# A two-layer decoder trunk on eight cores: the attention bias of all heads in the idle norm buffer instead of two per-head buffers

## Chip, cores and metric

One Trainium2 chip, all 8 of its cores. Each core runs the same program on its own data (one prompt sequence of 2048 positions and 16 sample sequences of 4); no core talks to another. The metric is the device time of one launch, in microseconds, taken on the slowest core.

## What is computed

The reference is one inference step of a decoder trunk of two layers, model width 1024:

```python
h = RMSNorm_pre(x)
x_r, q, k, v, g = split(h @ W_in)
A = RG_LRU(causal_conv4(x_r))                       # recurrent branch
B = band_attention(q, k, v, window=128)             # 8 query heads, 2 kv heads
x = x + RMSNorm_post((sigmoid(g_A)*(A @ W_A) + sigmoid(g_B)*(B @ W_B)) @ W_out)
u = causal_conv3(RMSNorm_pre2(x) @ W_up)
x = x + RMSNorm_post2((gelu(u_gate) * u_val) @ W_down)
```

Inside the attention, for each head and each block of 128 queries against 256 keys:

```python
s = q @ k.T * HEAD_DIM**-0.5 + rel_bias[bucket(distance)]   # -inf outside of the band
m = max(max(s), sink)
p = exp(s - m);  p = p / (sum(p) + exp(sink - m));  o = p @ v
```

The bias is a table of 8 heads x 128 queries x 256 keys. It depends on the distance alone, so it is the same for every block, pass and layer: 128 partitions x 8 x 256 floats, one megabyte.

## The kernel before

**Passes and slots.** The prompt is cut into four passes of 512 positions. The pairs of pass and layer are run in the order `MIX` (line 38): (0,0), (1,0), (0,1), (1,1), (2,0), (3,0), (2,1), (3,1). Slot s (0 to 8) runs the mixer of `MIX[s]` beside the feed-forward net (FFN) of `MIX[s-1]`, interleaved, so that TensorE has matmuls of the one while the other's elementwise steps run. The sample group rides along with pass 0, in the slots whose mixer or FFN has pass 0.

**The order.** `ORDER` is a hand-written list of words for each slot; every engine's program goes through it and does its part of each word. An engine works its part strictly in this order. The words that matter here: `up:j` (32 up projections, 16 matmuls each, with convolution and gelu behind them), `upend` (the last of these), `down:i` (8 down projections of 32 matmuls), `ats:w` (scores of wave w), `ate:w` (exponentials), `att:w` (transposes), `ato:w` (probabilities times values), `gl:i` and `ga:i` (gates with the two branches' output projections), `n1` and `n2` (the two halves of a norm), `out:i`. In all slots from 1 to 7 the attention waves come behind `upend`, between the last down projections and the first gates.

**A wave** w, from 0 to 7, is one head for the four blocks of 128 queries of the pass; wave 8 is the sample group. TensorE puts the four score blocks into two PSUM banks (line 800). VectorE adds the negated bias and takes the row's minimum with the negated sink in one instruction for each block (lines 1481 and following, `ats`), and gives each bank back after two blocks. ScalarE takes the exponentials (line 1166, `ate`), VectorE the reciprocals and the scaling (lines 1489, 1495), TensorE transposes (line 822), ScalarE copies the result to `PT` (lines 1185, 1187), TensorE multiplies with the values (line 844), ScalarE puts the result in place of the queries (line 1197).

**PSUM.** Seven banks go round among all of TensorE's products in the order of the program. The next product, of whatever kind, takes the bank that was given out seven turns ago and waits until that one has been emptied. A score bank that VectorE has not read holds up a gate's or a value product. In the trace's rows such a wait of TensorE stands as `<- DVE stt L1481`.

**The bias before.** In slot 0, SP loads the table into `bload` (word `bl`), VectorE negates it (`negb`, line 1570), and SP stores it to an HBM tensor `nbias`. From there ScalarE's queue loads one head at a time, 128 KB, into one of two buffers `biasp[w % 2]`. The first two loads stand at the word `bias2` (line 1241), every other one behind the exponentials of the wave two before it (line 1171), across the slots' ends too:

```python
s2, w2 = (s, w + 2) if w < 6 else (s + 1, w - 6)
if w < 8 and s2 < 8:
    e.dma_start(out=biasp[w2 % 2][:], in_=nbias[:, w2, :]).then_inc(bp_in[w2 % 2].tick(s2, w2), 16)
```

VectorE waits for it in front of the first block of each wave (`dve.wait_ge(bp_in[w % 2].at(s, w))`). That makes 64 loads in all.

**The normed input.** `h[0]` and `h[1]`, each 128 x 8 x 512 bf16 (1 MB over all partitions), hold the normed input of passes of even and odd number. In a slot the mixer reads `h[p % 2]` of its own pass and the FFN the other one. The FFN's buffer is filled at `n2:O` near the start of the slot, read by the up projections, last by `up:31`, and written again at the slot's end by `n2:D` or `n2:I`, behind all the waves.

**Weights.** 640 tiles of 128 x 2048, read as float32 and written as bf16 (`wslot<-...`), go through a ring of 7, fed by GpSimd's software queue: a tile is asked for when TensorE has finished the one 7 before it (line 1594). One up or down tile serves 16 matmuls of 512 columns.

**SP** carries the input, spill and state traffic: `xin` loads, `xspill` and output stores, state stores of the sample slots (`usc`) and copies of the K/V caches (`cache`). Its program waits in order, like an engine's.

Of the kernel before, what the change touches and what calls it, by code (L numbers as in the profile page):

```python
# [138 lines left out]
def norm_source(s):  # L139

    if s == 0:
# [148 lines left out]
def program(nc, sg, banks, counting):  # L290
# [51 lines left out]
    def keep(name, shape, dt=F32):  # L342
        nbytes = int(np.prod(shape[1:])) * (2 if dt == BF16 else 4)
        off = cur[0]
        cur[0] += (nbytes + 31) // 32 * 32
        return mk(name, shape, dt, off)
# [8 lines left out]
    vsn = keep("vsn", [64, 256], BF16)  # L355
    biasp = [keep("biasp%d" % i, [128, 256]) for i in range(2)]
    convhist = [keep("convhist%d" % l, [128, NCH, 3]) for l in range(DEPTH)]
# [10 lines left out]
    xs = keep("xs", [128, NCH, NS])  # L368
    h = [keep("h%d" % i, [128, NCH, TP], BF16) for i in range(2)]
    hs = keep("hs", [128, NCH, NS], BF16)  # L370
# [57 lines left out]
    xin.append(mk("xin1", [128, 4, TP], F32, RA + 16384))  # L428
    bload = mk("bload", [128, 8, 256], F32, RA)
    idload = mk("idload", [128, 128], F32, RA + 8192)  # L430
# [10 lines left out]
    nbias_st = sg.sig("nbias_st", 16)  # L441
    bp_in = [sg.sig("bp_in%d" % i, 16) for i in range(2)]
    const_ok = sg.sig("const_ok")
# [150 lines left out]
    def unit(s, w, i):  # L594

        if w == 8:
            return 192, ((0, 128), (128, 64))
        if mixer_of(s)[0] == 0 and i == 0:
            return 128, ((0, 128),)
        return 256, ((0, 128), (128, 128))  # L600

    def two(s, g):
# [321 lines left out]
    def scalar_program(e):  # L924
# [235 lines left out]
        def ate(s, w):  # L1160
            n = wave[s, w]
            tables(EXPS)
            for i in range(4):
                nk, kb = unit(s, w, i)
                act.wait_ge(banks.emptied("S", n, i // 2))
                r = e.activation(out=Sb[n % 2][:, i, 0:1 + nk], in_=Sb[n % 2][:, i, 0:1 + nk], func=AF.Exp,  # L1166
                                 bias=stt[n % 2][:, i:i + 1], scale=-1.0, accum_out=stt[n % 2][:, 4 + i:5 + i])
            r.then_inc(exp_ok.tick(n), 1)
            s2, w2 = (s, w + 2) if w < 6 else (s + 1, w - 6)
            if w < 8 and s2 < 8:  # L1170
                e.dma_start(out=biasp[w2 % 2][:], in_=nbias[:, w2, :]).then_inc(bp_in[w2 % 2].tick(s2, w2), 16)

# [64 lines left out]

        def bias2(s):
            act.wait_ge(nbias_st.at())
            for w in range(2):  # L1240
                e.dma_start(out=biasp[w][:], in_=nbias[:, w, :]).then_inc(bp_in[w].tick(0, w), 16)

        def consts(s):
# [3 lines left out]
            for l in range(DEPTH):  # L1247
# [4 lines left out]

        do = {"consts": consts, "bias2": bias2, "i1": i1, "nst": nst, "n1": n1, "kvk": kvk, "kvv": kvv, "q": q, "xr": xr, "up": up, "usc": usc, "usg": usg, "upend": upend, "down": down,
              "cast": cast, "gate": gate, "lexpa": lexpa, "lexpm": lexpm, "ls0": ls0, "ls1": ls1, "ls2": ls2,
# [15 lines left out]
    def vector_program(e):  # L1270
# [35 lines left out]
        def n2(s, kind, sn):  # L1306
            p, l, nm, ns, gp, (gn, gl_), smp = norm_info(kind, sn)
            if kind == "I" and sn == -1:
                dve.wait_ge(small_in.at())
            dve.wait_ge(rstd_ok.at(kind, sn, 2))  # L1310
            for c in range(NCH):
# [142 lines left out]
        def ats(s, w):  # L1454
# [16 lines left out]
            for i in range(4):  # L1471
                nk, kb = unit(s, w, i)
                t = full("S", n, i // 2)
                if w < 8:
                    dve.wait_ge(bp_in[w % 2].at(s, w))
                    bias, sk = (biasp[w % 2][:, 128:256] if nk == 128 else biasp[w % 2][:]), sinks[l][:, w:w + 1]
                else:
                    dve.wait_ge(bs_ok.at(s))
                    bias, sk = biass[:, i, :], sinks[l][:, 8 + i // 2:9 + i // 2]
# [88 lines left out]
        def negb(s):  # L1568
            dve.wait_ge(bias_in.at())
            e.tensor_scalar(bload[:], bload[:], -1.0, None, ALU.mult).then_inc(negb_ok.tick(), 1)  # L1570

# [195 lines left out]
    def sync_program(e):  # L1767
        sp = Eng(e, sg)

        def two_of(t, c2):  # L1770
# [123 lines left out]
        def upend(s):  # L1894
            p, l = ffn_of(s)
            if p == NPASS - 1:
                sp.wait_ge(pf_ok.at(s, 31, 1))
                e.dma_start(out=o_pf[l], in_=pfst[:].rearrange("p j v k -> p (j v k)")).then_inc(pf_out.tick(l), 16)

        def bl(s):  # L1900
            sp.wait_ge(banks.filled.at("xr", s, 0))
            e.dma_start(out=bload[:].rearrange("p h k -> p (h k)"), in_=biasp_d).then_inc(bias_in.tick(), 16)

        def negb(s):
            sp.wait_ge(negb_ok.at())
            e.dma_start(out=nbias, in_=bload[:]).then_inc(nbias_st.tick(), 16)

# [163 lines left out]
```

## Time and profile before

| what | value |
|---|---|
| time, median of 3 runs | 2692.55 us |
| lowest, highest | 2674.51, 2882.81 us |
| profiled execution, span of the slowest core | 2673.9 us |
| spans of the 8 cores | 2650.5 to 2673.9 us |
| TensorE matmuls busy | 2471.8 us, 92% |
| VectorE, ScalarE, GpSimd busy | 68%, 59%, 26% |
| read from HBM, written | 734.70 MB, 46.56 MB |

The span runs from the first to the last instruction of a core; the time of a launch has a little around it (the lowest time shown is the profiled span plus 0.6 us). The busy shares are averages over stages of different kinds: in the up and down stages TensorE runs nearly without a gap, and the gaps lie mostly in the attention stretches and at the norms. Rows with an arrow `<-` name what an engine waited for.

### The profile page before, as it was taken

What the parts mean: (1) busy time and instruction counts of PE and PEld (TensorE: products, weight loads), DVE (VectorE), ACT (ScalarE), POOL (GpSimd) and SP (SyncE); (2) the same over time, 40 slices, a digit from 0 to 9 for tenths busy, and PEclk for the clock granted to TensorE, in tenths of its full rate; (3) what the DMA queues carried; (4) which work ended last, traced back from release to release, by engine and by line L of the source; (5) the groups of instructions that cost most, each with busy time, mean ns of one, the idle gap of its engine ahead of it and who ended that gap; (6) DMA issues with size and microseconds to landing.
All of it is one profiled execution on the core that took longest, in us unless ns stands there. A gap on an engine that the chain in (4) does not pass through costs nothing.

```text
span 2673.9 us, 46599 instructions; the slowest of 8 cores (2650.5 to 2673.9 us)
## 1 busy us (share of the span) xinstructions
PE 2471.8 (92%) x14241; PEld 1206.8 (45%) x14512; DVE 1830.5 (68%) x3262; ACT 1577.3 (59%) x2681; POOL 693.0 (26%) x1260
## 2 busy tenths in 40 slices
PE   6889999999978999989999899999999999998897
PEld 3455445444434554544444444444444444444343
DVE  5756777658865577755878458874887558874891
ACT  5745548555674554865558455684558555683551
POOL 2312652112232166211322123211222113211130
PEclk9899999999989999999999999999999999999898
DMA  9899888999868888899998899899998999889796
GB/s 200 138 153 186 149 152 145 181 173 159 139 125 186 160 143 162 138 197 193 163 173 155 175 195 164 151 183 186 173 173 146 193 188 169 145 166 183 141 151 141
DMA packets 132162, 440.66 MB, mean 165 GB/s; under 512 B 15824, under 2 KB 30544, under 8 KB 131408
## 3 DMA queue, kind: packets, MB, share of 16 engines
q0 software_dynamic: 92160, 335.59, 76.9%
q1 hardware_dynamic: 29392, 92.72, 11.4%
q10 hardware_dynamic: 10368, 9.35, 1.7%
q8 instruction: 125, 2.05, 0.3%
q14 instruction: 117, 0.96, 0.2%
HBM read 734.70 MB, written 46.56 MB: 292 GB/s over the span
## 4 chain that ended last, share of the span: by engine, by line
PE 65%; DMA 13%; ACT 7%; issue 6%; DVE 5%; POOL 3%; ACTq 0%; DVEq 0%; SPq 0%; POOLq 0%
PE ps L628 60%; DMA wslot<-wup_r 5%; DMA biasp<-nbias 3%; DMA xin<-xp 3%; DMA wslot<-win_r 2%; PE ps L644 1%; ACT L932 1%; POOL cvs L1690 1%; ACT Sb L1166 1%; PE ps L772 1%; POOL tmps L1688 1%; DMA xin<-xspill 1%; DVE Sb L1481 1%; ACT rr L1131 1%; PE ps L822 1%
## 5 line engine op out<-in xcount | busy, mean ns | idle before, releaser
L628 PE MATMUL ps<-h,wslot 128*128 128x512 bf16 x6103 | 1421.5, 384 | 47.9 <-DMA wslot<-wup_r 13.3
L628 PEld LDWEIGHTS ps<-h,wslot 128*128 128x128 bf16 x6272 | 605.0, 99 | 748.4 <-issue 81.2
L1341 DVE SCALAR_TENSOR_TENSOR cvr<-ps,smalls,cvr 128x512 f32<-128x512 f32 x1024 | 700.6, 744 | 154.0 <-ACT cvr L1048 152.4
L1048 ACT ACTIVATE cvr<-ps,smalls 128x512 f32<-128x512 f32 x512 | 395.4, 779 | 279.9 <-PE ps L628 276.5
L628 PE MATMUL ps<-A,wslot 128*128 128x512 bf16 x2006 | 456.9, 383 | 13.2 <-DVE A L1353 7.5
L628 PEld LDWEIGHTS ps<-A,wslot 128*128 128x128 bf16 x2048 | 200.7, 99 | 255.2 <-issue 27.9
L1594 POOL DMA_DIRECT2D wslot<-wup_r x256 | 139.3, 547 | 574.3 <-PE ps L628 560.4
L1293 DVE TENSOR_TENSOR mbuf<-mbuf,rstd 128x512 f32<-128x512 f32 x128 | 82.4, 685 | 144.5 <-ACT rstd L960 144.5
L1353 DVE TENSOR_TENSOR A<-cvr 128x1024 bf16<-128x1024 f32 x128 | 168.2, 1316 | 10.3 <-ACT cvr L1059 10.3
L1222 ACT ACTIVATE sgt<-ps 128x512 f32<-128x512 f32 x120 | 70.7, 595 | 145.3 <-PE ps L628 144.4
L932 ACT ACT_TABLE_LOAD x112 | 143.7, 1283 | 8.1 <-issue 6.1
L1059 ACT ACTIVATE cvr<-cvr 128x1024 f32<-128x1024 f32 x128 | 134.7, 1053 | 20.2 <-POOL cvr L1658 15.0
L944 ACT ACTIVATE sq<-ps 128x512 bf16<-128x512 f32 x128 | 76.0, 594 | 114.6 <-PE ps L628 113.5
L1385 DVE SCALAR_TENSOR_TENSOR xc<-XR,smalls,xc 128x512 f32<-128x512 f32 x192 | 137.9, 786 | 0.0
L1166 ACT ACTIVATE Sb<-Sb,stt 128x257 f32<-128x257 f32 (+2 forms) x264 | 128.8, 497 | 10.8 <-DVE stt L1481 10.5
L644 PE MATMUL ps<-sq,ones_b 128*128 128x512 bf16 x233 | 86.5, 399 | 52.0 <-ACT sq L944 51.2
L1481 DVE CUSTOM_DVE_ANT_0 Sb<-ps,biasp,sinks 128x256 f32<-128x256 f32 (+1 forms) x256 | 106.4, 473 | 38.3 <-DMA biasp<-nbias 34.4
L1594 POOL DMA_DIRECT2D wslot<-win_r x144 | 77.3, 538 | 201.5 <-PE ps L628 134.2
L628 PE MATMUL ps<-lro,wslot 128*128 128x512 bf16 x502 | 122.8, 385 | 5.4 <-DVE stt L1481 4.8
L1536 DVE SCALAR_TENSOR_TENSOR sgt<-sgt,ps 128x512 f32<-128x512 f32 x56 | 38.5, 687 | 125.8 <-PE ps L628 88.5
L628 PE MATMUL ps<-merged,wslot 128*128 128x512 bf16 x500 | 119.7, 379 | 2.2 <-DVE merged L1540 1.4
L628 PE MATMUL ps<-qa,wslot 128*128 128x512 bf16 x503 | 120.2, 379 | 0.5
(170 smaller groups left out, 2669.8 us busy)
## 6 DMA issues: line engine op xcount, KB each, us to landing
wslot<-wup_r POOLq DMA_DIRECT2D x256, 512.0 KB, 12.4
wslot<-win_r POOLq DMA_DIRECT2D x144, 512.0 KB, 13.0
wslot<-wdn_r POOLq DMA_DIRECT2D x128, 512.0 KB, 9.8
xspill<-mbuf SPq DMA_DIRECT2D x48, 512.0 KB, 8.9
xin<-xspill SPq DMA_DIRECT2D x48, 512.0 KB, 11.9
xin<-xp SPq DMA_DIRECT2D x32, 512.0 KB, 16.4
wslot<-wlo_r POOLq DMA_DIRECT2D x32, 512.0 KB, 8.7
wslot<-wao_r POOLq DMA_DIRECT2D x32, 512.0 KB, 10.1
```

The costliest lines, as they stand in the source:

```text
L628: r = e.matmul(out(t), lhs(k), rhs(k), start=(k == 0), stop=(k == nk - 1))
L644: r = e.matmul(t[:, :], ones_b[:], sq[sq_no[kind, sn, ph, c] % 3][:], start=(c == 0), stop=(c == 7))
L932: e.preload_act_table_set(name)
L1048: e.activation(out=cvr[:, r, vg, 0:TP], in_=t[:, :], func=AF.Identity, scale=taps(l, 2, jj), bias=tapb(l, jj)).then_inc(cv_ok.tick(s, j, v ...
L1059: e.activation(out=cvr[:, r:r + 2, 1, 0:TP], in_=cvr[:, r:r + 2, 1, 0:TP], func=AF.Gelu_apprx_tanh).then_inc(gelu_ok.tick(s, q2), 1)
L1166: r = e.activation(out=Sb[n % 2][:, i, 0:1 + nk], in_=Sb[n % 2][:, i, 0:1 + nk], func=AF.Exp, bias=stt[n % 2][:, i:i + 1], scale=-1.0, acc ...
L1293: e.tensor_tensor(out=mbuf[:, c, :], in0=mbuf[:, c, :], in1=rstd[:], op=ALU.mult).then_inc(mscaled.tick(kind, sn, c), 1)
L1341: x = e.scalar_tensor_tensor(out=o, in0=t[:, :], scalar=taps(l, k, jj), in1=o, op0=ALU.mult, op1=ALU.add)
L1353: e.tensor_tensor(out=A[:, 2 * q2:2 * q2 + 2, :], in0=cvr[:, r:r + 2, 0, 0:TP], in1=cvr[:, r:r + 2, 1, 0:TP], op=ALU.mult).then_inc(A_ok.t ...
L1385: x = e.scalar_tensor_tensor(out=xc[:, c % 4, :], in0=XR[:, c % 4, k:k + TP], scalar=wcol(k, c), in1=xc[:, c % 4, :], op0=ALU.mult, op1=AL ...
L1481: r = e.tensor_tensor_reduce(out=Sb[n % 2][:, i, 1:1 + nk], in0=t[:, c0:c0 + nk], in1=bias, scale=1.0, scalar=sk, op0=ALU.add, op1=ALU.min ...
L1594: e.dma_start(out=wslots[n % RING][:], in_=src[l * per + i]).then_inc(w_in[n % RING].tick(*units[n]), 16)
```

## The change

The two buffers `biasp` are gone. In their place stand two buffers `biash[0]` and `biash[1]` of all eight heads (128 x 8 x 256 float32, 1 MB over all partitions), at the same addresses as `h[0]` and `h[1]`, which are of the same size. All of a slot's waves read the buffer of the slot's FFN pass.

- Slot 0: the table is loaded straight into `biash[1]`, negated there and stored to `nbias`; slot 0's waves read it in place. The two first loads (`bias2`) are gone.
- Slots 1 to 7: SP issues four transfers of 256 KB (two heads each) at the word `upend`, after waiting for the last up matmul (`up:31`), which was the last reader of that `h`. Each has its own semaphore `bp_in[i]`; VectorE waits for `bp_in[w // 2]`.
- The 62 loads in ScalarE's `ate` are gone.
- `n2:I` at the end of slot 0, which writes over `biash[1]`, waits for the store to `nbias`.
- The buffers behind `biasp` move 2 KB down in each partition of SBUF.

```diff
-    biasp = [keep("biasp%d" % i, [128, 256]) for i in range(2)]
...
-    h = [keep("h%d" % i, [128, NCH, TP], BF16) for i in range(2)]
+    h, biash = [], []
+    for i in range(2):
+        biash.append(mk("biash%d" % i, [128, 8, 256], F32, cur[0]))
+        h.append(keep("h%d" % i, [128, NCH, TP], BF16))
...
+    def heads_bias(s):
+
+        return biash[ffn_of(s)[0] % 2 if ffn_of(s) else 1]
...
-            s2, w2 = (s, w + 2) if w < 6 else (s + 1, w - 6)
-            if w < 8 and s2 < 8:
-                e.dma_start(out=biasp[w2 % 2][:], in_=nbias[:, w2, :]).then_inc(bp_in[w2 % 2].tick(s2, w2), 16)
...
-        def bias2(s):
-            act.wait_ge(nbias_st.at())
-            for w in range(2):
-                e.dma_start(out=biasp[w][:], in_=nbias[:, w, :]).then_inc(bp_in[w].tick(0, w), 16)
...
+            if kind == "I" and sn == 0:
+                dve.wait_ge(nbias_st.at())
...
-                    dve.wait_ge(bp_in[w % 2].at(s, w))
-                    bias, sk = (biasp[w % 2][:, 128:256] if nk == 128 else biasp[w % 2][:]), sinks[l][:, w:w + 1]
+                    dve.wait_ge(bp_in[w // 2].at(s) if s else negb_ok.at())
+                    bias, sk = heads_bias(s)[:, w, 256 - nk:256], sinks[l][:, w:w + 1]
...
-            e.tensor_scalar(bload[:], bload[:], -1.0, None, ALU.mult).then_inc(negb_ok.tick(), 1)
+            e.tensor_scalar(biash[1][:], biash[1][:], -1.0, None, ALU.mult).then_inc(negb_ok.tick(), 1)
...
         def upend(s):
             p, l = ffn_of(s)
+            if mixer_of(s):
+                if s == 1:
+                    sp.wait_ge(nbias_st.at())
+                sp.wait_ge(filled.at("u", s, 31, 1))
+                for i in range(4):
+                    e.dma_start(out=biash[p % 2][:, 2 * i:2 * i + 2, :], in_=nbias[:, 2 * i:2 * i + 2, :]).then_inc(bp_in[i].tick(s), 16)
```

The instruction order of TensorE, VectorE and GpSimd is otherwise the same; ScalarE loses the 64 loads and SP gains 28. ScalarE's queue in slot 0, at waves 3 and 4, before (`Sb` and `stt` are a wave's scores and row sums, `biasp_55` and `biasp_56` the two buffers):

```order
L1209 ACTIVATE mbuf<-ps 128x512 x2
L1197 CAST qa<-ps 128x512
L1166 ACTIVATE Sb_124,stt_128<-Sb_124,stt_128 128x129
L1166 ACTIVATE Sb_124,stt_128<-Sb_124,stt_128 128x257 x3
L1171 DMA biasp_56<-nbias 128x256
L1166 ACTIVATE Sb_123,stt_127<-Sb_123,stt_127 128x129
L1166 ACTIVATE Sb_123,stt_127<-Sb_123,stt_127 128x257 x3
L1171 DMA biasp_55<-nbias 128x256
L944 ACTIVATE sq_93<-xin_137 128x512
```

And now, in the same place:

```order
L1211 ACTIVATE mbuf<-ps 128x512 x2
L1199 CAST qa<-ps 128x512
L1171 ACTIVATE Sb_124,stt_128<-Sb_124,stt_128 128x129
L1171 ACTIVATE Sb_124,stt_128<-Sb_124,stt_128 128x257 x3
L1171 ACTIVATE Sb_123,stt_127<-Sb_123,stt_127 128x129
L1171 ACTIVATE Sb_123,stt_127<-Sb_123,stt_127 128x257 x3
L949 ACTIVATE sq_93<-xin_137 128x512
```

The two loads between the exponentials are gone, and nothing else has moved. SP's queue in slot 5, from the start of the slot to the first loads of `xin` for the FFN's norm, before (`o_sk<-ck` are cache copies, issued during the up stage; `convhist` is a state store):

```order
L1821 DMA xspill<-mbuf 128x1024 x4
L1862 DMA o_sk<-ck 16x7936 x3
L1868 DMA o_plc<-convhist_57 128x24
L1788 DMA xin_90<-xspill 128x1024 x2
L1788 DMA xin_137<-xspill 128x1024 x2
```

And now (`biash_78` is `biash[0]`):

```order
L1821 DMA xspill<-mbuf 128x1024 x4
L1862 DMA o_sk<-ck 16x7936 x3
L1901 DMA biash_78<-nbias 128x512 x4
L1868 DMA o_plc<-convhist_55 128x24
L1788 DMA xin_90<-xspill 128x1024 x2
L1788 DMA xin_137<-xspill 128x1024 x2
```

The four loads stand between the last cache copy of the up stage and the state store; the `xin` loads come behind them.

## Rows read from the trace of the kernel before

**Rows 1.** The table of the cores: span and mean granted TensorE clock.

```profile
core 3: 2650.5 us, clock 0.980
...
core 6: 2673.9 us, clock 0.974
```

**Rows 2.** Core 6: page, chain that ended last; TensorE's waits (us, times, longest).

```profile
PE ps L628 60%; DMA wslot<-wup_r 5%; DMA biasp<-nbias 3%; DMA xin<-xp 3%; DMA wslot<-win_r 2%; PE ps L644 1%; ACT L932 1%; POOL cvs L1690 1%; ACT Sb L1166 1%; PE ps L772 1%; POOL tmps L1688 1%; DMA xin<-xspill 1%; DVE Sb L1481 1%; ACT rr L1131 1%; PE ps L822 1%
...
PE ps L628 <- DMA wslot<-wup_r: 13.3, 11, 2.5
```

**Rows 3.** The bias buffer: idle VectorE (us, times) and landing, core 6; then core 3.

```profile
  DMA biasp<-nbias: 34.4, 12
...
DMA to landing us min/median/max: 2.8/8.5/18.2
...
  DMA biasp<-nbias: 21.6, 9
```

**Rows 4.** TensorE's waits: 130:160 (three), 455:470, 800:815, 1775:1790, 2365:2400.

```profile
PE ps L628 <- DVE stt L1481: 4.8, 1, 4.8
PE ps L800 <- DVE stt L1481: 1.6, 2, 1.2
PE ps L628 <- ACT sgt L1222: 1.2, 1, 1.2
...
PE ps L844 <- DVE stt L1481: 2.7, 2, 2.4
...
PE ps L844 <- DVE stt L1481: 5.5, 1, 5.5
...
PE ps L800 <- DVE stt L1481: 2.3, 2, 1.9
...
PE ps L844 <- DVE stt L1481: 2.1, 1, 2.1
```

**Rows 5.** TensorE's timeline in slot 0: start, us, instructions [idle before].

```profile
143.00 1.89 PE L628 MATMUL ps<-h,wslot 128*128 128x512 bf16 x8
149.72 3.57 PE L628 MATMUL ps<-lro,wslot 128*128 128x512 bf16 x8 [4.83 <-DVE stt L1481]
```

**Rows 6.** Attention of slot 3: length, busy PE, PEld, DVE, ACT, POOL, clock, DMA share, GB/s.

```profile
1090.00:1180.00 90.00, 87.58 (x672) 47.67 (x680) 73.33 (x181) 76.10 (x147) 18.80 (x33) 1.00 0.85 158
```

**Rows 7.** The V cache of the samples, slot 0: first use, issues, landing.

```profile
L849 PE MATMUL ps<-PT,Vs x32: 169/169/183, 173.3 to 174.9; 128*128 128x16 bf16 x32
L1736 POOL DMA_DIRECT2D Vs<-cvk x2: 557/561/565, 144.4 to 144.9; - x2
...
DMA to landing us min/median/max: 19.3/21.1/22.9
```

**Rows 8.** ScalarE's timeline in slot 0, around one issue.

```profile
120.25 0.60 ACT L1209 ACTIVATE mbuf<-ps 128x512 f32<-128x512 f32 x1
120.43 0.33 ACTq L1171 DMA_DIRECT2D biasp<-nbias  x1
120.74 0.59 ACT L1209 ACTIVATE mbuf<-ps 128x512 f32<-128x512 f32 x1
```

**Rows 9.** Slot 5: TensorE's first down matmuls; softmax steps (ns min/median/max, first, last start).

```profile
1692.92 6.64 PE L628 MATMUL ps<-A,wslot 128*128 128x512 bf16 x29
...
L1481 DVE CUSTOM_DVE_ANT_0 Sb<-ps,biasp,sinks x32: 473/482/486, 1730.7 to 1798.0; 128x256 f32<-128x256 f32 x32
```

**Rows 10.** DMA view: queues (packets, MB, share of engines); issues (KB each, us to landing).

```profile
q1 hardware_dynamic: 29392, 92.72, 11.4%
q10 hardware_dynamic: 10368, 9.35, 1.7%
...
wslot<-wdn_r POOLq DMA_DIRECT2D x128, 512.0 KB, 9.8
...
bload<-biasp SPq DMA_DIRECT2D x1, 1024.0 KB, 11.9
```

**Rows 11.** Slot 5 after the last up matmul; columns as in rows 6.

```profile
1692.00:1702.00 10.00, 9.56 (x45) 4.23 (x44) 8.10 (x12) 3.02 (x4) 3.06 (x7) 1.00 1.03 165
1712.00:1722.00 10.00, 8.90 (x41) 3.99 (x41) 5.01 (x5) 8.90 (x12) 1.38 (x2) 1.00 0.51 82
```

More of the change, by code:

```diff
@@ L428, in program @@
     xin.append(mk("xin1", [128, 4, TP], F32, RA + 16384))
-    bload = mk("bload", [128, 8, 256], F32, RA)
     idload = mk("idload", [128, 128], F32, RA + 8192)
@@ L441, in program @@
     nbias_st = sg.sig("nbias_st", 16)
-    bp_in = [sg.sig("bp_in%d" % i, 16) for i in range(2)]
+    bp_in = [sg.sig("bp_in%d" % i, 16) for i in range(4)]
     const_ok = sg.sig("const_ok")
@@ L1251, in consts @@
             act.wait_ge(const_ok.at("lam"))
-        do = {"consts": consts, "bias2": bias2, "i1": i1, "nst": nst, "n1": n1, "kvk": kvk, "kvv": kvv, "q": q, "xr": xr, "up": up, "usc": usc, "usg": usg, "upend": upend, "down": down,
+        do = {"consts": consts, "i1": i1, "nst": nst, "n1": n1, "kvk": kvk, "kvv": kvv, "q": q, "xr": xr, "up": up, "usc": usc, "usg": usg, "upend": upend, "down": down,
               "cast": cast, "gate": gate, "lexpa": lexpa, "lexpm": lexpm, "ls0": ls0, "ls1": ls1, "ls2": ls2,
@@ L1768, in sync_program @@
         sp = Eng(e, sg)
+        filled = banks.filled
         def two_of(t, c2):
@@ L1901, in bl @@
             sp.wait_ge(banks.filled.at("xr", s, 0))
-            e.dma_start(out=bload[:].rearrange("p h k -> p (h k)"), in_=biasp_d).then_inc(bias_in.tick(), 16)
+            e.dma_start(out=biash[1][:].rearrange("p h k -> p (h k)"), in_=biasp_d).then_inc(bias_in.tick(), 16)
         def negb(s):
             sp.wait_ge(negb_ok.at())
-            e.dma_start(out=nbias, in_=bload[:]).then_inc(nbias_st.tick(), 16)
+            e.dma_start(out=nbias, in_=biash[1][:]).then_inc(nbias_st.tick(), 16)
         do = {"bl": bl, "negb": negb, "il": il, "cache": cache, "out": out, "down": down, "nst": nst, "n1": n1, "kvv": kvv, "sc": sc, "skv": skv, "xrh": xrh, "lscan": lscan, "up": up,
```

2 rows, old and new, of the table ORDER are left out of this document.

## The prediction

> **What bounds the kernel now.** I read the table of the cores first: the slowest, core 6, spans 2673.9 us, the fastest, core 3, 2650.5 [rows 1]. Then the chain of waits: 3% of it, some 80 us, is time in flight of the small bias transfers [rows 2]. That is no gain yet, since TensorE works beside them; so I went to the bias buffer. On core 6 VectorE stood idle 34.4 us at 12 of its waits for them, with 8.5 us from issue to landing in the middle case and 18.2 us in the worst; on core 3 21.6 us at 9 [rows 3]. The reader should then ask what of this reaches TensorE, which does the most work, and look at its waits in the stretches around these idle times [rows 4]. TensorE stops there for a PSUM bank that VectorE has not emptied, because the softmax step that empties it stands behind the bias.
>
> **What goes.** Slot 0: 4.8 + 1.6 us directly, and 1.2 us behind ScalarE, which had stood behind the same step. Slots 1, 2 and 5: 2.7, 5.5 and 2.3 us; slots 4, 6 and 7 have one such wait each like slot 5's, of 1.2, 2.0 and 2.1 us [rows 4]. Slot 3 has no bias wait at all. Sum: 23.4 us. About a third of VectorE's idle 34.4 us was hidden under matmuls already issued, so 34.4 us is the upper bound of this term and zero the lower.
>
> A stop also costs clock. In slot 0 eight matmuls of 512 columns took 1.89 us before the stop of 4.83 us and 3.57 us behind it [rows 5], that is, the granted clock went from 2.4 to 1.2 GHz. In the same way matmuls are slow behind the stops of five of the seven slots (0, 1, 2, 5, 6), worth 2.2 + 1.4 + 2.9 + 0.9 + 0.9 = 8.3 us. Attention in slot 3, without a bias wait, has a granted clock of 1.00 over 90 us [rows 6]. Against taking it all: other waits stand in the same stretches. I take 6 us, bounds 0 and 8.3.
>
> **What is late next.** In slot 0 the sample cache's V halves are issued at 144.4 and 144.9, land after 19.3 and 22.9 us, so at 167.8 at the latest, and are first used at 173.3 [rows 7]. Margin 5.5 us; of slot 0's gain, 4.8 + 2.2 = 7.0 us lie behind the issue. V is then late by 1.5 us. The chain from scores to probabilities of the same waves runs through VectorE, ScalarE and VectorE again and was hidden by this stop; between 0 and the stop's 4.8 us I take 1.2 us for it, near the lower end, since only one pair of transposes asks for it that early. Plus 2.7 us.
>
> **The 64 transfers that leave ScalarE's queue.** Each issue takes 0.33 us, 21 us in all, but it stands beside ScalarE's work: one is issued at 120.43, inside an activation that runs from 120.25, and the next starts at 120.74, its usual half microsecond behind [rows 8]. I take zero; the bounds are 0 and -3 us. The two first loads of slot 0 went the same way. The negation and its store stay; the wait for that store in front of the norm at the end of slot 0 comes long after it has landed.
>
> **The 28 transfers that SP issues.** Each of slots 1 to 7 now issues 4 of 256 KB behind the last up matmul. Nothing of SP's is close behind them: the next x load stands at the fifth down tile. 28 issues at about 0.33 us are 9 us of a queue that mostly waits. Are they in time? In slot 5 the down matmuls begin at 1692.92 and the first softmax step is at 1730.7 [rows 9]: 37.8 us of lead, about the same in slots 2, 4 and 6 and more in the rest. A megabyte of the same bias landed in 11.9 us at the start [rows 10]. No wait for bias should be left.
>
> What do they push aside? SP's hardware queue moved 92.72 MB on q1 in 11.4% of the span, 305 us [rows 10], so 1 MB takes the 16 engines 3.3 us; the same bytes leave the attention stretch and ScalarE's queue, whose 9.35 MB on q10, nearly all of it bias, took 1.7% of the span, 4.9 us for 1 MB. But they come where the engines are full: share 1.03 in the 10 us after the last up matmul of slot 5, 0.51 in the stretch from 20 to 30 us after [rows 11]. The weights have a ring of 7 tiles, one per 16 matmuls; at 6.64 us for 29 [rows 9] that is 3.7 us each, so 25 us ahead, against a landing of 9.8 us for the down weights [rows 10]: 15 us of slack against 3.3 us of delay. That hides it, and the hole behind makes it good. The bounds are 0 and 7 x 3.3 = 23 us; I take 3 us, nearer to the first, because no wait for down weights stands in core 6's trace.
>
> *A rule against this.* Landing here goes little by size: 8.5 us for 128 KB in the middle case, 11.9 us for 1 MB [rows 3, 10]. The Trainium skill, "DMA: Bandwidth & Descriptors", section "Bandwidth", puts 1 MB at 6.15 us with nothing beside it. By its figure the burst could hold up the weights 7 x 6.15 = 43 us if nothing hid it, an estimate from that page; the sum stays with the row of q1.
>
> **Weights in general.** If TensorE stops less, it uses up tiles sooner. It waits 13.3 us for up weights now, 11 times [rows 2]. Bounds 0 and the whole gain; I take 4 us, since the ring's holes (0.51) leave room.
>
> **Sum.** -23.4 - 6 + 2.7 + 0 + 3 + 4 = -19.7 us. The fastest of the three runs shown, 2674.51 us, is the profiled span plus 0.6 us; from it: **2655 us**. The median of the three is 2692.55, 18 us above, so a median taken like it could be as high as 2673. Check from another side: core 3 lost 12.8 us less at bias waits than core 6 and was 23 us shorter; with the waits gone the slowest core should come near the faster ones of before.
>
> **Rivals.**
> 1. *The gain is given back to weights.* The engines' share is near 1.0 in most of each slot, and a slot's time may be what its tiles take to arrive; the stops then turn into waits for `wslot` in the next up stage. For it: 11 such waits today. Against: TensorE is busy 9.56 of 10 us at a share of 1.03 [rows 11], so the transfers keep up with it even there. It gives -2 to -8 us: 2669.
> 2. *Slower: the burst starves the down stage.* Four transfers come at once where the share is 1.03; the first down tile needs two weight tiles that were asked for before and are still in flight. If they land over 15 us late, TensorE stops once a slot for 3.3 us and takes the next matmuls at 1.2 GHz for 1.7 us more (3.57 against 1.89): 7 x 5 = 35 us. Against the gain of 25 that is +12 with the rest: 2687. It decides from about 3 us of stop per slot. Against: the 15 us of slack in the ring.
> 3. *The cascade is longer.* All 80 us of the chain were in flight at bias; VectorE and ScalarE both run ahead once it is gone, and later stops (for probabilities and norms) shrink too, with clock at 1.00 as in slot 3. Upper bound 34.4 + 8.3 + 3 = 46: 2632.
> 4. *The change doesn't do what it says*: the loads come late because SP is held by an earlier wait in its queue. Of its entries before, state stores and cache copies wait only for earlier up tiles, so I give this little; it would look like rival 2.
>
> **How the numbers follow.** Forecast (-10 to -30 us) 0.55, own range 2645 to 2665; rival 1 0.22; rival 2 with 4 0.10; rival 3 0.13. Eight in ten: from 2634, nearly rival 3's bound, to 2687, rival 2's value, which also takes in rival 1 in a launch 18 us slower, as the median of the three was. 2% is 54 us, about what a measurement of this kernel can tell from no change: faster by more needs more than rival 3's bound, 0.03; slower by more needs twice rival 2, 0.03; within 0.94.
>
> **What would show it.** Right: no idle time of VectorE before the softmax step that ends with a DMA; TensorE's stops behind that step under 3 us in all instead of 25; attention's granted clock above 0.97 in slots 5 to 7; bias landing before its first use by 15 us or more; the slowest core shorter by about 20 us. Wrong: waits of TensorE for `wdn_r`, or more than 20 us for `wup_r`; a wait for the V cache of over 3 us; a bias landing over 35 us.

## The result, and the profile after the change

The changed kernel took 2650.55 us, median of 4 runs (2647.69 to 2653.98). Its ratio to the kernel before is 0.9888, 95% interval 0.9863 to 0.9912; a second measurement in a later job gave 0.9898 (0.9880 to 0.9917), so it is about 1% or 27 to 30 us faster: under the 2% that counts as a difference here, but surely not zero. Executions in which the cores of a die ran at a lower clock are left out of every comparison.

The tables of this section and the next ones are worked out from the trace: for each of the 8 cores and each slot the stretch from the first down matmul to the first output matmul ("attention"; in slot 0 from the start) and the stretch from the last output matmul to the next slot's first down matmul ("up"), read from the view by windows. Idle is the length less TensorE's busy time, lost work is the length times (1 - granted clock), and both are means over the cores, since one core's clock comes in coarse steps. The view rounds the clock to two decimals, and that moves such a sum by up to some 2 us: unrounded, the clock's loss in attention fell by 14.1 and 14.5 us in the two profiles of the changed kernel, where the table shows 12.3 and 12.7. TensorE's busy time in the same stretches, for the same matmuls, fell by 11 and 10 us. The profiled execution of before is set against these two.

| mean of 8 cores, us | before | after | after, second job |
|---|---|---|---|
| mean of the cores' spans | 2661.1 | 2638.4 | 2631.6 |
| attention: TensorE idle | 122.6 | 107.1 | 105.7 |
| attention: lost to the clock | 37.5 | 25.2 | 24.8 |
| up: TensorE idle | 39.9 | 43.2 | 37.7 |
| up: lost to the clock | 14.5 | 14.9 | 14.8 |
| TensorE's waits for `stt` (VectorE's softmax step) | 17.7 | 2.5 | 2.4 |
| its waits for weight slots | 16.4 | 22.3 | 16.7 |

And by slot, for the attention stretches:

| slot | 0 | 1 | 2 | 3 | 4 | 5 | 6 | 7 |
|---|---|---|---|---|---|---|---|---|
| length before | 189.1 | 152.1 | 184.9 | 157.3 | 151.9 | 146.8 | 147.1 | 145.1 |
| after less before | -11.7 | 1.1 | -5.1 | -0.5 | -3.3 | -1.5 | -2.4 | -3.1 |
| second job less before | -10.7 | 0.7 | -4.9 | -1.0 | -4.3 | -1.9 | -2.2 | -3.0 |
| waits for `stt` before | 5.4 | 1.1 | 1.9 | 0.5 | 2.2 | 2.9 | 1.9 | 2.0 |
| waits for `stt` after | 0.3 | 0.1 | 0.0 | 0.7 | 1.3 | 0.1 | 0.0 | 0.0 |

The table of the cores, to be read against [rows 1]: core 6 is still the slowest, by 0.1 us.

```profile
core 2: 2625.0 us, clock 0.983
...
core 5: 2646.0 us, clock 0.985
core 6: 2646.1 us, clock 0.981
```

The chain of waits of core 6, against [rows 2]: the 3% of the small bias transfers are gone, and nothing of the new ones stands in their place.

```profile
PE ps L633 61%; DMA wslot<-wup_r 4%; DMA wslot<-win_r 3%; DMA xin<-xp 3%; ACT Sb L1171 2%; PE ps L649 2%; ACT L937 1%; POOL cvs L1689 1%; PE ps L777 1%; DMA xin<-xspill 1%; POOL tmps L1687 1%; DVE h L1317 1%; PE ps L827 1%; PE ps L849 1%; D
```

The new buffer in the view of its tile, core 6, against [rows 3]: what VectorE was idle for before its softmax step, then the time from issue to landing. VectorE no longer waits for a bias; its 34.4 us at 12 places became 9.2 us at 5, all for TensorE's scores.

```profile
  PE ps L805: 9.2, 5
...
DMA to landing us min/median/max: 8.5/12.6/21.7
```

TensorE's waits on core 6 over the whole span (us, times, longest). The first line is of before and the second of the changed kernel: waits for ScalarE's squares (`sq`), the first step of a norm. The next three are for weights, and the last three answer to [rows 4]: `stt` 25.6 us in all before, now 1.7 + 0.6 + 0.4 = 2.7.

```profile
PE ps L644 <- ACT sq L944: 51.2, 25, 8.2
```

```profile
PE ps L649 <- ACT sq L949: 44.1, 24, 9.1
PE ps L633 <- DMA wslot<-wup_r: 19.1, 14, 3.2
...
PE ps L633 <- DMA wslot<-win_r: 6.6, 5, 2.7
...
PE ps L633 <- DMA wslot<-wdn_r: 2.9, 3, 1.4
PE ps L827 <- DVE stt L1480: 1.7, 4, 0.9
PE ps L777 <- DVE stt L1480: 0.6, 2, 0.4
...
PE ps L633 <- DVE stt L1480: 0.4, 1, 0.4
```

TensorE's timeline in slot 0 at the place of [rows 5]: no stop of 4.83 us, and the group behind it takes 1.89 us instead of 3.57.

```profile
133.34 1.89 PE L633 MATMUL ps<-h,wslot 128*128 128x512 bf16 x8
135.06 1.89 PE L633 MATMUL ps<-lro,wslot 128*128 128x512 bf16 x8
```

The V cache, against [rows 7]: issued at 139.0 and 139.5 instead of 144.4, first used at 160.8 instead of 173.3, and landing in 14.9 to 17.2 us instead of 19.3 to 22.9. TensorE does not wait for it, with some 4 us to spare on this core and 0.6 us on the tightest, core 2 (landed at 157.9 at the latest, first used at 158.5).

```profile
L854 PE MATMUL ps<-PT,Vs x32: 169/169/183, 160.8 to 162.3; 128*128 128x16 bf16 x32
L1735 POOL DMA_DIRECT2D Vs<-cvk x2: 548/552/557, 139.0 to 139.5; - x2
...
DMA to landing us min/median/max: 14.9/16.0/17.2
```

The first softmax step of slot 5, 38 us behind the first down matmul at 1671.6 as in [rows 9], and the queues, against [rows 10]: 7.34 MB more on SP's, 8.39 MB fewer on ScalarE's.

```profile
L1480 DVE CUSTOM_DVE_ANT_0 Sb<-ps,biash,sinks x32: 474/480/484, 1709.5 to 1775.9; 128x256 f32<-128x256 f32 x32
```

```profile
q1 hardware_dynamic: 33424, 100.06, 13.1%
q10 hardware_dynamic: 1152, 0.96, 0.1%
```

Slot 0, windows of 20 us on core 6 (columns as in rows 6), first of before, then of after. The clock was below 1.00 in four of these five windows before, and in two after; in 100:120 both kernels have a long stop, for ScalarE's `mbuf`, of 4.2 us before and 4.8 us after, but before two groups of eight matmuls behind it ran at half rate (3.57 and 3.54 us), and after one (3.55), the next taking 1.89 us.

```profile
60.00:80.00 20.00, 12.96 (x96) 6.74 (x95) 11.83 (x20) 12.63 (x23) 12.59 (x13) 0.83 0.86 134
80.00:100.00 20.00, 14.57 (x102) 7.09 (x105) 19.11 (x48) 16.99 (x32) 3.57 (x7) 0.91 0.62 107
100.00:120.00 20.00, 14.80 (x104) 7.70 (x105) 15.05 (x37) 17.82 (x29) 3.02 (x5) 0.74 0.97 182
120.00:140.00 20.00, 17.10 (x138) 9.01 (x139) 12.73 (x39) 12.01 (x37) 9.23 (x16) 1.00 0.98 157
140.00:160.00 20.00, 15.06 (x145) 9.51 (x146) 9.54 (x45) 9.25 (x28) 2.12 (x4) 0.83 1.03 158
```

```profile
60.00:80.00 20.00, 12.96 (x96) 6.55 (x94) 13.43 (x23) 12.12 (x23) 12.53 (x15) 0.83 0.73 126
80.00:100.00 20.00, 15.53 (x127) 8.20 (x128) 19.47 (x49) 18.05 (x33) 4.03 (x8) 1.00 0.67 118
100.00:120.00 20.00, 13.48 (x103) 6.78 (x102) 15.05 (x40) 17.91 (x31) 3.31 (x6) 0.91 0.89 177
120.00:140.00 20.00, 19.39 (x163) 10.67 (x162) 15.18 (x54) 11.99 (x38) 10.26 (x19) 1.00 1.03 173
140.00:160.00 20.00, 20.00 (x216) 12.90 (x215) 7.71 (x29) 15.01 (x44) 1.19 (x3) 1.00 1.03 168
```

### The profile page after: what moved, and what is told of

The parts are those of the page before. It is cut to its first block, busy times and chain, and to the rows that moved or that the text cites. A ratio compares the mean times of both kernels' runs of the same rounds, so it can differ in the third digit from the quotient of the medians.

```text
span 2646.1 us, 46807 instructions; the slowest of 8 cores (2625.0 to 2646.1 us)
## 1 busy us (share of the span) xinstructions
PE 2477.4 (94%) x14512; PEld 1201.5 (45%) x14512; DVE 1830.5 (69%) x3262; ACT 1577.8 (60%) x2681; POOL 692.6 (26%) x1260
## 4 chain that ended last, share of the span: by engine, by line
PE 66%; DMA 11%; ACT 8%; issue 6%; DVE 5%; POOL 3%; DVEq 0%; ACTq 0%; SPq 0%; POOLq 0%
PE ps L633 61%; DMA wslot<-wup_r 4%; DMA wslot<-win_r 3%; DMA xin<-xp 3%; ACT Sb L1171 2%; PE ps L649 2%; ACT L937 1%; POOL cvs L1689 1%; PE ps L777 1%; DMA xin<-xspill 1%; POOL tmps L1687 1%; DVE h L1317 1%; PE ps L827 1%; PE ps L849 1%; DMA wslot<-wdn_r 1%
## 5 line engine op out<-in xcount | busy, mean ns | idle before, releaser
L1352 DVE TENSOR_TENSOR A<-cvr 128x1024 bf16<-128x1024 f32 x128 | 168.3, 1316 | 10.7 <-ACT cvr L1064 10.7
L649 PE MATMUL ps<-sq,ones_b 128*128 128x512 bf16 x256 | 93.5, 396 | 44.7 <-ACT sq L949 44.1
L1480 DVE CUSTOM_DVE_ANT_0 Sb<-ps,biash,sinks 128x256 f32<-128x256 f32 (+1 forms) x256 | 106.2, 471 | 9.3 <-PE ps L805 9.2
## 6 DMA issues: line engine op xcount, KB each, us to landing
wslot<-wup_r POOLq DMA_DIRECT2D x256, 512.0 KB, 12.7
wslot<-wdn_r POOLq DMA_DIRECT2D x128, 512.0 KB, 10.7
xin<-xspill SPq DMA_DIRECT2D x48, 512.0 KB, 12.5
xin<-xp SPq DMA_DIRECT2D x32, 512.0 KB, 14.1
```

Source lines behind the costliest of these rows:

```text
L649: r = e.matmul(t[:, :], ones_b[:], sq[sq_no[kind, sn, ph, c] % 3][:], start=(c == 0), stop=(c == 7))
L1352: e.tensor_tensor(out=A[:, 2 * q2:2 * q2 + 2, :], in0=cvr[:, r:r + 2, 0, 0:TP], in1=cvr[:, r:r + 2, 1, 0:TP], op=ALU.mult).then_inc(A_ok.t ...
L1480: r = e.tensor_tensor_reduce(out=Sb[n % 2][:, i, 1:1 + nk], in0=t[:, c0:c0 + nk], in1=bias, scale=1.0, scalar=sk, op0=ALU.add, op1=ALU.min ...
```

## The experiments

Twelve runs follow, of the changed kernel with one edit (run 9: as it is). Beside the ratio stands the mean over the cores' spans of all executions that are compared, since it scatters less than the slowest core; it is compared with the kernel before of the same job: 2664.0 in the first (runs 1 to 4), 2662.3 in the second (5 to 8), 2653.4 in the third (9 to 11), 2651.3 in the last. The changed kernel's own first measurement had 2638.1.

### 1. The old transfers, read by nobody

```diff
+ biasu = [keep("biasu%d" % i, [128, 240]) for i in range(3)]
...
+ if w < 8 and s2 < 8:
+     unread_load(s2, w2)
...
```

(Each load goes into the buffer of the third one before it, and ScalarE waits for that one first; no engine's idle time in the trace ends with such a wait.)

> The changed kernel, and beside it the 64 per-head transfers of the old kernel, issued by ScalarE at their old places into three small buffers that nobody reads (240 of 256 columns each, 120 KB). The bias itself still comes from the whole buffer. Theory (the gain is VectorE's waits for the bias, the TensorE stops behind them and the clock after those): nobody waits for these transfers, so the time stays within 3 us of the changed kernel, ratio to the kernel before 0.988 to 0.991, TensorE's waits for stt under 4 us. Rival (ScalarE's 64 issues, some 0.07 us each, and their traffic beside the weights were what cost): the time goes back by 10 us or more, ratio 0.993 to 1.000, with TensorE's waits for PT, xcb or the weight slots grown.

Measured: ratio 0.9911 (0.9892 to 0.9931), mean of the cores 2644.9, 7 us above the changed kernel. In the profiled execution slots 1 to 7 keep 11.9 us of gain (14.8 in the changed kernel), and slot 0 keeps only 2.9 of 11.7. Waits for `stt` are 2.4 us, as in the changed kernel. What slot 0 waits for instead, core 6:

```profile
L1753 POOL DMA_DIRECT2D Vs<-cvk x2: 550/554/557, 141.2 to 141.7; - x2
...
  PE ps L855: 6.9, 1
...
DMA to landing us min/median/max: 22.7/25.2/27.8
```

The V cache lands in up to 27.8 us instead of 17.2, and TensorE waits 6.9 us for it (5.9 us in the mean). It is issued 2.2 us later on this core, but in the mean over the cores no later (138.8 against 137.9 and 138.9), and there too the slower half lands in 26.8 us instead of 18.4 and 16.7. Neither theory had this: the issues are free, but the transfers of slot 0 cost by what they lie beside. VectorE's wait ahead of its first softmax step, for eight 16 KB stores of new K and V rows, points the same way and does not settle it: 8.8 us in the mean before and 5.2 here, but 4.8 and 6.5 in the two profiles of slots 1 to 7 alone, which keep slot 0's transfers, and 2.4 to 5.1 in the kernels without them.

### 2 and 3. Slot 0 alone, slots 1 to 7 alone

```diff
...
- bias, sk = heads_bias(s)[:, w, 256 - nk:256], sinks[l][:, w:w + 1]
+ bias, sk = heads_bias(s)[:, w, 256 - nk:256] if s == 0 else biasp[w % 2][:, 256 - nk:256], sinks[l][:, w:w + 1]
...
```

(slot 0 alone; the other run has the two sides exchanged, and each has the transfers that belong to it.)

> The change in slot 0 alone: its attention reads the negated bias in the large buffer, while slots 1 to 7 keep the two per-head buffers loaded by ScalarE. Theory: slot 0's stretch is 11 to 13 us shorter than before, by 7.6 us of stops and the clock behind them; the other slots' attention stretches are as before, and the stretches of the up stage too (no burst); ratio 0.9945 to 0.9965. Rival (slot 0's gain is only its stops, and the clock comes back whatever ended them): slot 0 shorter by 7 us or less, ratio 0.997 or more. TensorE's waits for stt about 18 us, all in slots 1 to 7.

> The change in slots 1 to 7 alone: four 256 KB transfers a slot, while slot 0 keeps the old buffer, the store, the per-head loads and their waits. Theory: slot 0 as before, the attention stretches of slots 1 to 7 together 14 to 17 us shorter, the up stretches 2 to 5 us longer; ratio 0.9925 to 0.996; together with the run of slot 0 alone it adds up to the changed kernel's gain within 4 us. Rival (the two parts share one cause, such as the 64 issues): they do not add up, one of them carries over 22 us.

Measured: 0.9956 (0.9931 to 0.9981) and 0.9892 (0.9865 to 0.9918). Slot 0 alone: its stretch -11.2 us, with 6.7 us less idle time (44.7 to 38.0) and 4.6 us less lost to the clock (10.6 to 6.0), as expected. The waits for `stt` were 12.5 us and not 18: 18 is the whole kernel's sum before, of which slots 1 to 7 had 12.3. Slots 1 to 7 alone: their attention stretches -17.2 us, slot 0's -2.5. The up stretches were not longer but some 3 us shorter (2.7, and 3.7 in run 10). The parts came to 1.5% against 1.1% for both; runs 9 and 10 settle that.

### 4. No reload

```diff
+ bias, sk = heads_bias(s)[:, w, 256 - nk:256] if s == 0 else biasp[w % 2][:, 256 - nk:256], sinks[l][:, w:w + 1]
...
- for i in range(4):
-     e.dma_start(out=biash[p % 2][:, 2 * i:2 * i + 2, :], in_=nbias[:, 2 * i:2 * i + 2, :]).then_inc(bp_in[i].tick(s), 16)
+ for i in range(2):
+     e.dma_start(out=biasp[i][:], in_=nbias[:, i, :]).then_inc(hp_in[i].tick(), 16)
```

> The changed kernel without its four transfers a slot: two heads' bias is loaded once, in slot 1, into small buffers that stay, and every head of slots 1 to 7 reads one of the two (the other six heads' bias is left out of slots 1 to 7). It prices the burst of 1 MB a slot. Theory: the burst costs what the waits for weights grew by, so the waits for the three weight tensors fall from 28.6 us to about 19 us and the time by 5 to 10 us against the changed kernel, ratio 0.985 to 0.987; slot 1's attention stretch, which gained nothing, gains 3 us here. Rival 1 (the ring's slack hides the burst, and the waits for weights differ by chance): within 2 us of the changed kernel, ratio 0.988 to 0.990. Rival 2 (by the size of the transfers alone, 37.8 us of lead against some 13 us landing a slot): over 15 us faster than the changed kernel, ratio under 0.983.

(In slots 1 to 7 the bias of six heads is left out.) Measured: 2648.3 and 2650.8 us in two executions, mean of the cores 2634.9. That is 3 us under the changed kernel's first measurement; set against the kernel before of its own job it is -29.1 us, where the changed kernel has -22.4 in the third job. So seven megabytes cost some 3 to 7 us, at the edge of what these executions resolve, which is the theory's lower end or rival 1. Weights 17.4 us. Slot 1's stretch is -0.2 us against +1.1 and +0.7 in the changed kernel: the burst took about 1 us of slot 1's gain, by waits for weights (1.1 and 1.3 us there, 0.2 here), and not the 3 us expected.

### 5. The burst twice

```diff
+ for i in range(4):
+     e.dma_start(out=nspare[s - 1][:, 2 * i:2 * i + 2, :], in_=nbias[:, 2 * i:2 * i + 2, :]).then_inc(hp_in[i].tick(s), 16)
```

> The changed kernel with its burst doubled: behind the four transfers to the buffer SP issues four more of 256 KB each, to memory that nobody reads. Theory after the last runs (the ring of weights hides the burst; the waits for weights differ between executions by themselves: mean over the cores 16.4 us before, 22.3 changed, but 13.1, 16.3 with the burst and 17.4 without): 1 MB more a slot costs under 4 us in all, ratio 0.987 to 0.991; the landing of the bias grows from 12.8 to some 20 us, still under 37. Rival (the burst costs, and is just hidden by luck): waits for weights over 30 us in the mean, ratio 0.993 or more.

Measured: 0.9977 (0.9949 to 1.0005); mean of the cores 2656.4, 5.9 us under the kernel before where the changed one has 22.4 to 25.9, so the second burst costs 16 to 20 us. Weights 37.4 us in the mean. My theory missed, and so did its landing time: on core 6 the bias itself, issued ahead of the second burst, landed in 11.3 us in the middle case and not in some 20. TensorE's waits on core 0 (for `wdn_r` 0 us on this core before, 3.2 in the changed kernel):

```profile
PE ps L635 <- DMA wslot<-wdn_r: 24.3, 9, 5.6
PE ps L635 <- DMA wslot<-wup_r: 19.0, 13, 3.2
```

So the ring of weights hides most of one megabyte at the end of the up stage and not two: the mechanism of the prediction's second rival is real. A little of it shows with one burst already: in the mean over the cores the waits for `wdn_r` are 0.3 to 0.6 us in the three kernels without a burst (before, runs 2 and 4), 0.9 to 3.6 in those with one, and 20.3 here. The second megabyte cost about 18 / 7 = 2.6 us a slot. (The Trainium skill, "DMA: Bandwidth & Descriptors", section "Bandwidth", puts 1 MB at 6.15 us; here less than half of that reached TensorE, and this copy went from memory to memory.)

### 6. The burst later

```diff
+ if oc == 0 and mixer_of(s):
...
+     sp.wait_ge(filled.at("f", s, 0))
...
```

> The changed kernel with its four transfers issued when the first output of the down stage is done instead of when the last up matmul is, some 8 to 15 us later, where the load on the DMA engines is at its lowest. Theory (the burst costs nothing where it is): within 2 us of the changed kernel, ratio 0.987 to 0.990, no wait of VectorE for the bias in slots 1 to 6. Rival (the burst at the end of the up stage delays the down weights, 2.9 us of waits on core 6): 3 to 6 us faster, ratio under 0.9875, with no wait for wdn_r.

Measured: 0.9895 (0.9828 to 0.9962), mean of the cores 2634.2, weights 19.4 us; no bias wait. Repeated as run 11.

### 7. Unread transfers in slots 1 to 7 only

(The edit is shown against run 1.)

```diff
- if w < 8 and s2 < 8:
+ if w < 8 and 0 < s2 < 8:
...
```

> The changed kernel with the unread per-head transfers of slots 1 to 7 alone (56 of 120 KB, ScalarE, old places); slot 0 has none. In the run with all 64 slot 0 lost 8.8 us of its gain again while TensorE waited 5.9 us in the mean for the V cache. Theory (it is the traffic of slot 0's eight transfers beside the V cache's that cost there, and the issues cost nothing elsewhere): slot 0's stretch is back at 11 to 12 us under the kernel before, no wait for the V cache, the other slots as in that run; ratio 0.986 to 0.989. Rival (the issues cost a little in every slot): ratio 0.990 or more, with the attention stretches of slots 1 to 7 3 us or more longer than in the changed kernel.

Measured: 2653.85 us in one execution, so no ratio; mean of the cores 2639.4. Slot 0 is back at -10.1 us with no wait for the V cache. Slots 1 to 7 have -11.2 us against -14.8, of which 3.7 lie in slot 4 alone (0.4 against -3.3) where run 1 has the same (-0.1); elsewhere they agree within 0.6. So the per-head transfers cost next to nothing in six of seven slots and some 3 us in slot 4, and the traces show by what way. Near the end of slot 4 SP loads the input of the next pass, four `xin<-xp` of 512 KB, and ScalarE's squares of it stand in front of TensorE's next norm. In the four kernels with per-head transfers in this slot (before, runs 1, 2 and 7) these loads land in 15.8 to 17.7 us in the mean, ScalarE waits 11.2 to 14.4 us for them and TensorE 4.4 to 6.5 us for `sq`; in the ten profiles without, it is 11.7 to 14.4, 8.1 to 10.5 and 2.5 to 4.1 us. Over the whole span TensorE's waits for `sq` are 45.5 to 48.0 us in the four and 39.9 to 43.6 in the ten. No run moved these transfers alone, so that it is their traffic, and not something else that the four share, is read from the profiles and not shown.

### 8. A stall put back

```diff
+ if s and w == 4:
+     for i in range(4):
+         dve.wait_ge(bp_in[i].at(s))
+     for i in range(2):
+         e.tensor_reduce(out=spare[:, i:i + 1], in_=heads_bias(s)[:].rearrange("p h k -> p (h k)"), axis=mybir.AxisListType.X, op=ALU.max)
```

> The changed kernel with one delay on VectorE in each of slots 1 to 7: two reductions over the bias buffer, some 2.2 us each, ahead of the fifth head's softmax step. It prices a wait of VectorE of some 4.4 us at one place, seven times, with no transfer in it. Theory (a wait of VectorE stops TensorE for part of it, and the clock falls behind the stop): the attention stretches of slots 1 to 7 grow by 10 to 25 us in sum, of which a third or more is work lost to the clock, TensorE's waits for stt from 2.5 to 8 us or more in the mean. Rival (the clock's loss in the kernel before came from something else than the stops, the per-head transfers or ScalarE's issues): TensorE's idle time grows and the work lost to the clock stays at 25 us in the attention stretches.

Measured: 0.9979 (0.9957 to 1.0001); mean of the cores 2662.3, the whole gain gone. Attention stretches of slots 1 to 7 against the changed kernel's: 12.0 - (-14.8) = 27 us longer (just above the 10 to 25 of the theory), for seven delays of 2 x 2.28 = 4.6 us, 32 us in all. `stt` waits 17.1 us; idle in attention 124.8 against 107.1, lost to the clock 36.8 against 25.2. That is 0.66 us of clock for each us of idle time, by an edit that adds no transfer (by TensorE's busy time in these stretches, 10 us longer for the same matmuls, it is 0.59): the rival, by which stops cost no clock, fell. That transfers cost none beside them is not shown: with the per-head transfers back and the bias waits gone, runs 1 and 7 lost 24 us to the clock in slots 1 to 7 (unrounded), where the changed kernel lost 20 and the kernel before 29. One such stop, TensorE's timeline in slot 3 of core 6 (in 1128:1148 the clock was 0.91, at this place in the changed kernel 1.00): sixteen small matmuls behind the stop take 1.93 us, where eight of them take 0.61 us at full clock further down.

```profile
1131.35 1.89 PE L634 MATMUL ps<-lro,wslot 128*128 128x512 bf16 x8
1137.17 1.93 PE L850 MATMUL ps<-PT,Vt 128*128 128x128 bf16 x16 [3.94 <-DVE stt L1486]
1138.90 1.06 PE L806 MATMUL ps<-kT,qa 128*128 128x256 bf16 x4
1139.75 1.06 PE L828 MATMUL ps<-identb,Pn 128*128 128x128 bf16 x8
...
1144.18 0.61 PE L828 MATMUL ps<-identb,Pn 128*128 128x128 bf16 x8
```

### 9, 10 and 11. The changed kernel, slots 1 to 7 alone and the later burst once more

> The changed kernel once more, beside the next two on one chip. Slot 0 alone gave 0.9956 and slots 1 to 7 alone 0.9892, whose product is 0.9848, against 0.9888 for both. Theory (the waits for weights differ between executions, 13 to 22 us in the mean over the cores, and hid part of it; the parts add up): 0.985 to 0.988 here, and the mean over the cores' spans 6 to 11 us under that of the run with slots 1 to 7 alone. Rival (the parts don't add up: what slot 0 gains is waited away later, for the weights): 0.988 to 0.990, under 5 us below it, and the waits for weights again above 20 us in the mean.

> Slots 1 to 7 alone once more, in the same job. Theory (additive): 0.990 to 0.994, with waits for weights of 16 us or more in the mean. Rival (not additive): 0.988 to 0.990 again.

> The later burst once more, as the candidate to beat the changed kernel: its two undisturbed executions had a mean over the cores' spans of 2634.2 us against 2638.1 of the changed one. Theory (the place of the burst is worth nothing where the ring hides 1 MB): ratio within 0.001 of the changed kernel's in this job. Rival: 3 us or more faster than it in the mean over the cores, with the waits for the down weights gone.

Measured, against one kernel before: 0.9898 (0.9880 to 0.9917), 0.9935 (0.9917 to 0.9952) and 0.9904 (0.9881 to 0.9928); mean of the cores 2631.0, 2639.0, 2630.8. The parts now add up: 0.9956 x 0.9935 = 0.9891, and slot 0 is worth 8 us. Weights 16.7, 16.7 and 14.9 us: the 22.3 us of the first profile of the changed kernel were that execution's, as before had 16.4. The changed kernel's ratio is outside the additive theory's range (0.985 to 0.988) and yet the parts add up, because run 10 came out 0.4% above run 3, just at the ends of both intervals. The later burst is worth nothing.

### 12. Slot 0's store later

```diff
- def negb(s):
+ def ats(s, w):
+     if s or w != 2:
+         return
      sp.wait_ge(negb_ok.at())
+     sp.wait_ge(filled.at("S", wave[s, w], 0))
```

> The changed kernel with slot 0's store of the negated bias (1 MB, now issued at 42 us where the load on the DMA engines is 1.0) issued behind the third head's scores, some 40 us later, where their load is 0.67; only slot 1's transfers read it. Theory (slot 0's gain is larger than its bias stops because transfers leave the neighbourhood of the small K and V stores and of the V cache): VectorE's wait for the stores ahead of its first softmax step, 1.8 us on core 6, goes; slot 0's stretch 1 to 4 us shorter still than in the changed kernel, ratio 0.986 to 0.9895. Rival (slot 0 is now bound by ScalarE's chain, squares and gates, 13 and 9 us of TensorE's waits): slot 0's stretch as in the changed kernel within 1 us. A third outcome: the store, now nearer to the V cache's transfer, makes that late, slot 0 longer by 2 us or more with a wait for the V cache.

Measured: 0.9893 (0.9865 to 0.9922), slot 0 -11.5 us, as in the changed kernel: the rival. The store moved from 42 to 103 us, and VectorE's wait for the small stores fell to 1.1 us in the mean. On core 6 the step behind it began at 64.63 instead of 68.13, and its next instruction, which waits for TensorE's scores in both, at 70.77 instead of 73.07 (a wait of 5.92 us instead of 4.35); slot 0 became no shorter by it. The third outcome came near: the V cache's slower half landed in 20.8 us in the mean, against 18.4 and 16.7 in the changed kernel, 0.6 us before its use.

```profile
64.63 0.23 DVE L1468 COPY Sb<-sinks 128x2 f32<-128x2 f32 x2
70.77 0.35 DVE L1480 CUSTOM_DVE_ANT_0 Sb<-ps,biash,sinks 128x128 f32<-128x128 f32 x1 [5.92 <-PE ps L805]
```

No version was measurably faster than the changed kernel.

## Why the prediction was right or wrong

The forecast of 2655 us was 4 us above the median, and the measured time lies in its own range, but the gain is 27 to 30 us by the ratios where 19.7 was summed. Two steps of the prediction failed. The clock was put at 6 us with a bound of 8.3, and 10 to 14 us came back. And the removed transfers were put at nothing beside other transfers; the runs show their traffic in the landing of the V cache and, as far as profiles without a run of their own can show it, of the x loads. Two smaller terms were too large: V being late (+2.7, none came) and the weights (+3 and +4, where the burst cost 3 to 7 at most and nothing stood beside it). All four err to the same side; the first term, 23.4 read from core 6 where the mean core gained 15.2, errs to the other and covers part of it. That the time came out within 4 us all the same is in part luck of the base: the sum was taken from 2674.51 us, the fastest execution shown, while the ratio puts the kernel before at 2650.55 / 0.9888 = 2680.6 us. Point by point:

- **What goes (-23.4).** Held on core 6: 25.6 us of `stt` waits became 2.7. But core 6 was the core with the most of them; the mean over the cores fell by 15.2. The size holds for the slowest core of this one execution, and in others of the same kernel another core was the slowest; read as the gain of any core it is too large. Slot 1's 2.7 us were of this kind: 1.1 in the mean, of which the waits for weights in that slot took back 0.8 to 1.0.
- **The clock (-6, bound -8.3).** This term failed, and its bound with it: 12.3 us in the mean in attention, 12.7 on core 6 (43.1 to 30.4), and between 10 and 14 by the other two ways of counting above. I had priced only the groups of matmuls right behind the bias stops. In slot 0 these were 2.2 us on core 6, and 8.0 us came back (13.4 to 5.4), since the clock also rose in 80:100 and 100:120, where no bias stop of any size stands. Run 8 shows that stops cost clock, 0.66 us per us of idle time; by that figure 16 us of idle would have given 10. That the gain in 80:120 comes from VectorE being earlier there was not tested by itself.
- **What is late next (+2.7).** It did not come in the changed kernel. The V cache was issued 5.4 us earlier and landed 6 us faster at the latest. Run 1 shows that the mechanism is there and what hid it: with the transfers put back beside it, TensorE waited 6.9 us for the cache on core 6. The step overlooked that the removed transfers are traffic beside the very transfer that comes next on the path. On core 2 the margin was down to 0.6 us. The chain from scores to probabilities (+1.2 of it) gave 0.3 us: in slot 0 TensorE's waits for `Pn` and `PT` went from 0.3 to 0.6 us in the mean.
- **ScalarE's issues (0).** Held as issues (runs 1 and 7). As traffic they are not free. The prediction saw that these bytes leave the attention stretch and put it at nothing: put back, those of slot 0 cost 8.8 us of the stretch, and those of slot 4 3.7. TensorE's waits for `sq` fell from 47.6 us before to 43.6 and 41.3 in the mean, a gain that no term of the sum had.
- **SP's burst (+3) and weights in general (+4).** Together too large: the burst cost 3 to 7 us at most (run 4), and the waits for weights in general were 16.4 us before and 16.7 in the second profile, so nothing beside it. In the first the waits were 22.3, 5.9 us more, which alone would have seemed to confirm +7. The 15 us of slack stand, and run 5 shows where they end.
- **The rivals.** The gain was not given back to weights (1). The burst does not starve the down stage (2), beyond 3 us at most; twice the burst does. Of the longer cascade (3) the part in slot 0 came, which with the clock makes the gain larger than the forecast. (Its bound was 46 us, which from 2674.5 is 2629; the 2632 given leaves the last 3 us out.) The loads are in time (4 out).
- **What would show it.** No bias wait, `stt` under 3 us, landing 15 us ahead of its use (25.6 us or more): all seen. One idle time of VectorE before its softmax step still ended with a DMA, not of the bias but the small stores, 1.8 us on core 6. The waits for `wdn_r`, named as a sign against, came as 2.9 us on core 6. They are the burst's small price at most: runs with one burst had 0.2 to 2.8 there, run 4 without it 0.4.

## What to carry to other kernels

Price a removed transfer twice: as the wait that it ends, and as traffic beside the transfer that is next on the path; the second was the part of slot 0 and of slot 4 that the bias waits do not show. Where an engine that sheds stops is TensorE, add a share of the idle time again for the clock (about 0.6 in this kernel, by one run), rather than the matmuls seen to be slow right behind each stop. And read a term of a few us from all cores and more than one execution: the waits for weights alone moved by 6 us between two executions of one kernel. And count the gain from the same level as the time: the fastest execution shown lay 6 us under the level that the ratio gives.

## What the runs showed of the hardware

That 1 MB a slot into engines with a share of 1.03 cost 3 to 7 us in seven slots and the second 1 MB 16 to 20 us was not expected: with the first, the waits for down weights stay at 3.6 us or less, with the second they reach 20.3. (The first goes from memory to SBUF, the second from memory to memory.) And the same transfer of 1 MB, the two V halves, landed in 17.2 us or in 27.8 us at the latest, by what lay beside it.
